# Second product of a blockwise triangular inverse restricted to the odd blocks of columns

## The edit

The product `XT` reads from `t_t`, and writes to PSUM, only every second block of columns, the odd ones of blocks of 2, 4, 8, 16 or 32; the subtraction reads and writes the same columns. The number of instructions stays as it was; a matmul has 32 columns in place of 64, in runs of the block's length, and a subtraction 128 elements per partition in place of 256.

```diff
--- before.py
+++ after.py
@@ -1231,6 +1231,13 @@
 
         def rows_of(c):
             return slice(C * c, C * c + C)
+
+        def upper(x, n):
+
+            b = 2 << n
+            if len(x.shape) == 2:
+                return x.rearrange("p (q z r) -> p q z r", z=2, r=b)[:, :, 1]
+            return x.rearrange("p h (q z r) -> p h q z r", z=2, r=b)[:, :, :, 1]
 
         def rows_in(j):
 
@@ -1802,7 +1809,8 @@
                 def merge(j, n, q):
                     rows, hs = rows_in(j), slice(4 * q, 4 * q + 4)
                     dve.wait_ge(ev["xt_mm"], level_at(j, n, q))
-                    tt(tts[j % 2][rows, hs], tts[j % 2][rows, hs], q4(AA[q], 1)[rows], ALU.subtract).then_inc(ev["ttn"], 1)
+                    t = upper(tts[j % 2][rows, hs], n)
+                    tt(t, t, upper(q4(AA[q], 1)[rows], n), ALU.subtract).then_inc(ev["ttn"], 1)
                     if n < levels_of(j) - 1:
                         dve.wait_ge(ev["ttn"], level_at(j, n, q))
                         flip(j, q)
@@ -2024,7 +2032,8 @@
                     pe.wait_ge(ev["x_sb"], level_at(j, n, q))
                     for h in range(4 * q, 4 * q + 4):
                         for c in Tile(j).halves:
-                            mm = quad(AA[q], c, c, (4 + h % 4) * C, xm, tts[j % 2], h, **one)
+                            rows = rows_of(c)
+                            mm = mm_(upper(q4(AA[q], 1)[rows, h % 4], n), xm[rows, h, :], upper(tts[j % 2][rows, h], n), **one)
                     mm.then_inc(ev["xt_mm"], 1)
 
                 def turn(j, q):
```

## What the kernel has to compute

```python
def rwkv_mix(p, shift_prev, s0, ...):
    ...
    def step(s, inp):
        r_t, w_t, k_t, v_t, kk_t, a_t = inp
        sa = jnp.einsum('bhvk,bhk->bhv', s, -kk_t)
        s = s * w_t[:, :, None, :] + sa[..., None] * (kk_t * a_t)[:, :, None, :] + v_t[..., None] * k_t[:, :, None, :]
        return s, jnp.einsum('bhvk,bhk->bhv', s, r_t)
    ...
    s_fin, o = lax.scan(step, s0.astype(f32), (tm(r), tm(decay), tm(k), tm(v), tm(kk), tm(a)))
```

## Where the time went without the edit

| | us |
|---|---|
| median of 3 runs (lowest, highest) | 731.11 (728.04, 734.38) |
| the profiled execution's own time | 724.73 |
| its span, slowest core | 723.0 |
| TensorE matmuls busy | 616.0 (85%) |
| VectorE busy | 408.1 (56%) |
| POOL busy | 275.0 (38%) |
| ScalarE busy | 248.4 (34%) |

### Profiler output for the unedited kernel

How to read it: one execution, slowest core, us unless ns; L and a number is a source line. 1 busy time by engine, 2 the same in 40 slices (tenths; PEclk the granted TensorE clock), 3 DMA queues, 4 the chain that set the end, 5 groups by cost and what they waited for, 6 DMA issues and landing times.

```text
span 723.0 us, 18378 instructions; the slowest of 8 cores (704.8 to 723.0 us)
## 1 busy us (share of the span) xinstructions
PE 616.0 (85%) x7726; PEld 567.8 (79%) x7726; DVE 408.1 (56%) x954; ACT 248.4 (34%) x537; POOL 275.0 (38%) x389
## 2 busy tenths in 40 slices
PE   1799987698999963699899979999999989898794
PEld 1789976697899853698798868888888878787694
DVE  2938983658584301174667664656668855613323
ACT  4913131031312110628253616436444328222202
POOL 6613598777970001237515140333333533000000
PEclk9799999699969986999999997989999979869698
DMA  7744223061513129626440403022223030303232
GB/s 224 176 90 145 90 59 78 9 108 58 108 34 50 35 65 272 190 100 197 76 153 2 152 2 126 29 62 91 75 80 91 34 117 3 119 1 114 99 114 99
DMA packets 60674, 67.33 MB, mean 93 GB/s; under 512 B 30808, under 2 KB 45016, under 8 KB 60592
## 3 DMA queue, kind: packets, MB, share of 16 engines
q1 hardware_dynamic: 55920, 65.85, 31.2%
q10 hardware_dynamic: 4672, 0.31, 0.4%
HBM read 56.61 MB, written 8.13 MB: 90 GB/s over the span
## 4 chain that ended last, share of the span: by engine, by line
PE 43%; DVE 8%; ACT 7%; DMA 2%; issue 2%; SPq 1%; DVEq 0%; ACTq 0%
PE bank L1976 15%; PE bank L1970 11%; PE bank L1966 3%; PE bank L2066 3%; DMA y_raw<-s_y_chunks 2%; PE bank L2199 2%; PE bank L2042 2%; PE bank L2152 1%; PE bank L2136 1%; PE bank L1984 1%; PE bank L2058 1%; ACT L1530 1%; ACT neg_z L1460 1%; PE bank L1962 1%; PE bank L2145 1%
## 5 line engine op out<-in xcount | busy, mean ns | idle before, releaser
L1970 PE MATMUL bank<-h_ext,own_w 128*128 128x136 f32 (+1 forms) x704 | 115.9, 315 | 23.1 <-DMA own_w<-in_w_in 14.8
L1970 PEld LDWEIGHTS bank<-h_ext,own_w 128*128 128x128 f32 x704 | 100.0, 210 | 30.3 <-DMA own_w<-in_w_in 15.0
L339 PE MATMUL proj_ps<-h_hi,w_high 128*128 128x384 f32 (+1 forms) x312 | 109.2, 350 | 0.8 <-PEq L195 0.8
L340 PE MATMUL proj_ps<-h_lo,w_high 128*128 128x384 f32 (+1 forms) x312 | 104.4, 334 | 0.0
L341 PE MATMUL proj_ps<-h_hi,w_low 128*128 128x384 f32 (+1 forms) x312 | 104.0, 333 | 0.0
L1416 POOL TENSOR_TENSOR ab_levels<-ab_t,level_masks 128x512 f32<-128x512 f32 x33 | 48.1, 1483 | 66.3 <-DVE ab_t L1768 66.3
L339 PEld LDWEIGHTS proj_ps<-h_hi,w_high 128*128 128x128 f32 x312 | 62.6, 201 | 2.0 <-ACT proj_out L223 1.1
L340 PEld LDWEIGHTS proj_ps<-h_lo,w_high 128*128 128x128 f32 x312 | 62.7, 201 | 0.0
L341 PEld LDWEIGHTS proj_ps<-h_hi,w_low 128*128 128x128 f32 x312 | 62.4, 200 | 0.0
L1805 DVE TENSOR_TENSOR t_t<-t_t,bank 128x256 f32<-128x256 f32 (+1 forms) x84 | 33.5, 407 | 48.4 <-PE bank L1976 47.8
L1976 PE MATMUL bank<-t_t,x_m 64*64 64x64 f32 x1312 | 56.3, 228 | 2.7 <-ACT x_m L1460 2.4
(11 more groups left out here) (338 smaller groups left out, 1269.5 us busy)
## 6 DMA issues: line engine op xcount, KB each, us to landing
own_w<-in_w_in SPq DMA_DIRECT2D x10, 2048.0 KB, 10.2
w_raw<-in_w_in SPq DMA_DIRECT2D x13, 512.0 KB, 4.4
own_w<-in_w_up SPq DMA_DIRECT2D x3, 2048.0 KB, 10.7
projected<-proj_out SPq DMA_DIRECT2D x9, 516.5 KB, 3.8
raw<-projected SPq DMA_DIRECT2D x8, 580.5 KB, 5.3
xt<-in_x_window SPq DMA_DIRECT2D x8, 512.0 KB, 7.5
s_u_chunks<-proj_out SPq DMA_DIRECT2D x4, 516.0 KB, 3.1
s_u<-s_u_chunks SPq DMA_DIRECT2D x32, 64.5 KB, 2.9
```

What stands on the lines that cost most here:

```text
L339: pe.matmul(out, whi, xhi, start=first, stop=False)
L340: pe.matmul(out, whi, xlo, start=False, stop=False)
L1970: mm = mm_(region(n, EXT - first), wv[:, m, k], e.h_ext[:, k, first:EXT], **ends)
```

## A guess before measuring

The prediction took TensorE to bound the stretch with the inverse's steps. It summed 15 us from the second product plus 2 from the subtraction minus 4 for gaps to 13 us saved, giving 718 us, range 708 to 730.

## Timing with the edit

Change in run time: +1.9%.

The kernel became slower, not faster: 736.73 us (median of 6 runs, 731.96 to 744.19) against 730.85 us (6 runs, 717.88 to 734.38) of the kernel before. In some executions one half of the chip's cores runs at a lower granted clock than the other and the time is longer; the ratios in this document leave such executions out. Here the ratio is 1.0191 (95% interval 1.0132 to 1.0250); the plain medians differ by less, 736.73 / 730.85 = 1.008. The loss is thus somewhere between half a per cent and two, and there is no gain of the size forecast.

A forecast was written before the change was run, and what follows sets the result against it.

The forecast's parts named there:

- TensorE bounds the stretch, and what is saved there comes off the end: Inverse's steps: TensorE busy 57.16 of 60 us from 340 to 400 us, so savings should mostly shorten the run.
- with half the columns the passes come 15 to 22 ns apart in place of 30, which gives 10 to 20 us: Second product, 1312 passes: halved columns cut the spacing from 30 ns, saving 10 to 20 us, likeliest 15.
- the subtraction falls to about 284 ns, worth 2 us: Subtraction, 84 times: from 406 ns towards 284, 10 us of VectorE, of which 2 us counts in the sum.
- 4 us are given back in gaps, where the fill becomes too short for the chain: Between the inverse's steps: gaps open where other work no longer covers the chain, costing 4 us.
- slower if a 32-column product costs as much as one of 64 and the clock falls by a few per cent from 340 to 640 us, to 740 us: From 340 to 640 us: some 280 busy us grow by 3%, to about 740 us; slower by over 1%, chance 0.07.

## Looking back

### Why the prediction was wrong

The forecast was 718 us (708 to 730), faster by 13 us, from 15 us of TensorE time, 2 us of VectorE time and 4 us given back. The kernel took 736.73 us against 730.85.

**The main cause of the measured outcome is TensorE's clock behind the last 16 thin products.** They are the second products of the sample tile (the change makes the second product of each level of a triangular inverse 32 columns wide in place of 64), the last steps of the inverse. On some cores the clock drops to 1.2 GHz 14 to 18 us before the inverse ends, with the change and without it. With 64 columns in those 16 products it was back at 2.4 GHz by the end of the inverse; with 32 it mostly was not. With only these 16 thin the kernel took 735.34 us against 730.33 (ratio 1.0116, 1.0036 to 1.0197); with the other 640 thin and these 16 at full width, 727.75 (0.9984, 0.9953 to 1.0016). In the profile the 19 us behind the inverse show a granted clock of 0.50 on the slowest core, where the kernel before shows 1.00, and from the last second product to the end it takes 83.3 us in place of 76.6; in the mean of the eight cores 79.9 in place of 75.4. By the records of the granted clock, the clock dropped there on 9 of 16 cores in two executions of the whole change, and on 7 of the 9 the low stretch ran on past the end of the inverse; with these 16 products alone thin it dropped on 4 of 8 cores and ran on on 2. In three executions with the sample tile's products at full width (the kernel before, the one with the short subtraction alone, the one with the prompt tiles alone thin) it dropped on 15 of 24 cores and ran on on none, though on 9 of the 15 it ended only 0.3 to 0.8 us before the last second product. The Trainium skill, page "TensorE: Matmul & The Clock Gate", section "What's actually happening", says of the clock that "the default state is throttled, and activity releases the throttle"; the trace agrees in that whether the clock came back hung on a few products, but here a TensorE that was busy 18.17 of 19 us stayed at 0.50.

**Step: TensorE bounds the stretch, and what is saved there comes off the end.** Right as to the bound: TensorE is still busy 57.04 of 60 us from 340 to 400 us. There was just nothing saved: from 340 to 640 us it is busy 277.2 us on the slowest core, and was 278.6.

**Step: with half the columns the passes come 15 to 22 ns apart in place of 30, which gives 10 to 20 us.** This is the step that failed. 32 passes take 1.12 us where they took 1.15, and the whole group is busy 54.4 us in place of 56.3: 1.9 us, not 15. By the dense runs a pass comes 29 ns after the one before in place of 30. The 15 ns had been read from products that go over all four quarters of the array; these go over two, and per quarter both come to 60 ns a pass (4 x 15, 2 x 30). Halving the moving side left it so, and halving the stationary side in its place too (32 passes in 1.08 us). So the width of neither operand sets this pace at this size. The Trainium skill, same page, section "Back-to-back issue gap", gives one spacing for all matmuls of 1 to 64 columns, about 25 ns at the least; the trace agrees that going from 64 to 32 changes next to nothing, but four quarters show 15 ns (32 passes in 0.69 us), below that floor, so a pace per quarter fits these rows better than a floor per instruction.

**Step: the subtraction falls to about 284 ns, worth 2 us.** The duration was right (275 ns), the 2 us were not. VectorE's busy time on it fell from 33.5 to 22.5 us, while the wait in front of it went from 48.4 to 51.3 us: it waits for the product. With the short subtraction alone the kernel took 730.09 us against 730.33 (1.0012, 0.9970 to 1.0055).

**Step: 4 us are given back in gaps, where the fill becomes too short for the chain.** Small: TensorE's idle time from 340 to 640 us went from 21.5 to 22.8 us on the slowest cores, 1.3 us.

**Step: slower if a 32-column product costs as much as one of 64 and the clock falls by a few per cent from 340 to 640 us, to 740 us.** The first condition held, and nothing in the rows had shown a product of 32 columns in two quarters to be any cheaper, so the chance of 0.07 was far too small. The second did not: the mean clock from 340 to 640 us is 0.94 on the slowest core after and was 0.93 before. The clock was lost at another place, which the forecast's sum put at nothing: the 20 us or so behind the inverse, where the state update's small products and the fill alternate. That 740 us lies near the measured 736.73 is therefore luck in part.

What stays open is the size, 0.5 or 1.9 per cent, since the return of the clock differs between executions, and what in the 16 products decides it. It is not the number of moving columns alone: with all 64 of them and half the stationary columns, a low stretch of 41.0 us ran past the end of the inverse on three of four cores, in one execution of a kernel that computes other values. Nothing between 32 and 64 columns was run.

### What to carry to other kernels

Before you price a smaller matmul, find rows of one that runs in the same quarters of the array, one after the other in the same order; a rate read from products that spread over more quarters says nothing about it (here 15 ns a pass on four quarters, 29 on two). Where a pass has a fixed time in its quarter whatever its columns, as here, cutting columns saves nothing, and it can cost the clock; look at the granted clock just behind the stretch that gets thinner, and at the end of the program first. Undo a change in its last few instances before you undo all of it: here 16 products of 656 carried the loss.

### What the runs showed of the hardware

In these traces a pass of a 64x64 product costs about 60 ns of its quarter of the array at 2.4 GHz. The timeline of the kernel after, core 5, has a group on a single quarter:

```profile
632.54 1.14 PE L1984 MATMUL bank<-w_z,t_t 64*64 64x64 f32 x16
```

With 0.218 us for one pass, (1.14 - 0.218) / 15 = 61 ns apart; on two quarters it was 30 in the kernel before (32 passes in 1.15 us: (1.15 - 0.218) / 31), on four 15 (32 in 0.69 us). What the 60 ns consist of was not settled: neither 32 moving columns (32 passes in 1.12 us on two quarters) nor 32 stationary ones (1.08 us) shortened them by much.

A clock that was not back by the end of the inverse stayed low for long: the stretch lasted 27 to 41 us on the 7 cores with the whole change, against 17.1 us on core 0 of the kernel before, although TensorE has hardly any idle time in it (busy 36.17 of the 37 us around the end of the inverse on the slowest core after).
